# One encoder layer step on eight Trainium2 cores: q by blocks of 32 tokens, the MLP norm factored out, interleaved output units and one spread of the last roots

## The chip, the cores and the metric

The kernel runs as one program on the 8 cores of one Trainium2 chip. The cores exchange nothing: each takes 256 of the 2048 prompt tokens and 4 of the 32 sample tokens. The metric is device time in microseconds (us) of the slowest core, as the median of several runs.

## What is computed

The reference is one layer of a hybrid encoder in fp32 (model width 1024), cut here to what matters:

```python
h = x + merge(pool_branch(n), attention(n), gates(n)) @ w_out        # n = rmsnorm(x) * g_mix
h = h + square(relu((rmsnorm(h) * g_mlp) @ w_up)) @ w_down           # w_up 1024x4096, w_down 4096x1024
y = rmsnorm(h) * g_final                                             # rmsnorm(h) = h / sqrt(mean(h*h) + 1e-6)
# attention: 8 query heads of 64 in 2 groups of 4, each group with one key/value head; chunks of 64 tokens,
# a token reads its own chunk and the one before; a learned sink per head joins the softmax
```

Other outputs are the rotated keys, the values and the pooling inputs of the newest tokens.

## The kernel before, in words

Everything is feature-major: a tile is 128 features by N = 260 tokens of the core (256 prompt, 4 sample; 352 with halo and history for keys and values), 8 such tiles to the width of 1024. The matmuls are a split fp32: each weight tile and each activation is cut into a rounded high part and a low rest (fp32r), and a product is three matmuls of 260 columns, high by high, high by low, low by high (`three`, L358 to L362). A **unit** is one output tile of 128 features over 8 row tiles, so 24 matmuls. The list `UNITS` (L65 to L72) fixes the order: 6 head units (q, k, v), then unit 6 on: gate, pool inputs `xp`, gates `gp` and `ga`, the `ao` units (attention up-projection and pooling), 8 `out` units, 32 `up` units, and 8 `down` products of 4 units each.

Each engine walks this list by its own program, with semaphores between them. SP loads a unit's weights (512 KB) into one of 7 raw buffers. ScalarE (ACT) copies them to the high part (`split_high`, five units ahead), VectorE (DVE) subtracts for the low part (`split_low`, four ahead, recorded at the helper's line L743), TensorE (PE) multiplies into one of 4 PSUM banks, and DVE takes the bank out. `step(u)` on ACT (L641) and DVE (L852 on) is what each does after unit u.

Attention is woven into units 12 to 21. For chunk c, PE multiplies scores after unit `SCORES_AT[c]`, DVE takes row maxima (`row_max`, L795), ACT the exponentials (`exps`, L611), DVE divides in the next unit (`norm_probs`, L807), PE transposes the probabilities after `PROBS_AT[c]`, ACT copies them out, PE multiplies by the values after `VALUES_AT[c]`, and ACT and DVE split the result into `attH` and `attL`. The scores of a chunk wait for the exponentials of the chunk before, since they share a bank. A row of scores is a token and a head: q lies in `qbuf` as token, then head (`qbuf[:, :, i]` is written with a stride of 4 elements, L784). GpSimd (POOL) meanwhile multiplies q and k by the rotation angles and makes the pooling sums.

The first three `out` units are grouped (`out_group`, L425): their first six row tiles, then the last two of each, as the last merged tiles come late. After each, DVE adds x to give `h` and ACT and DVE split `h` times the gain into `nH`, `nL`, which unit `up 0` multiplies; each row tile of it waits for its `nL` (L416). The squares of h are summed by DVE, then by one PE product after `up 1` (L532). ACT takes the root (L581), DVE inverts (L773), and each `up` unit's relu multiplies by the inverse root `rms_h` (L875).

At the end the last `down` sum is added in two halves (L880), ACT squares them (L591), PE sums the squares per token (L541), ACT takes roots (L593), DVE inverts them (L930), and PE spreads them over the partitions into two PSUM tiles (L549): VectorE scales six tiles of y from the first, and ACT copies the second to SBUF for GpSimd to scale two (L1000). Five DMAs write y.

## Time and profile before

| | us |
|---|---|
| median of 3 runs (338.92 to 339.47) | 339.33 |
| the profiled execution, own time | 337.8 |
| its span, slowest core (cores 335.4 to 336.1) | 336.1 |
| PE busy (97% of the span) | 325.9 |
| DVE busy (66%) | 220.8 |
| ACT busy (52%) | 176.2 |
| POOL busy (14%) | 45.4 |

The span runs from the first to the last instruction of the slowest core, here core 3; the execution's own time has 1.7 us around it. Busy times of engines lie beside each other. The page cuts the span into 40 slices, and PEclk is the granted TensorE clock in tenths of full speed:

```profile
PE   8999999999999999999999999999999999999983
DVE  1795999988578979758666666777445444444302
ACT  4784835676545657567555555555344344434100
PEclk9988999999999998899899999999999999999995
```

### The profile page before, as it was taken

To read this page: it belongs to the slowest core of one execution; us is meant where nothing else is said; L and a number is where in the kernel's file an instruction comes from. 1 tells how busy PE (TensorE), PEld (TensorE's weight loads), DVE (VectorE), ACT (ScalarE), POOL (GpSimd) and SP (SyncE) were. 2 spreads that over 40 slices of the span, in tenths; PEclk is the share of its full clock that TensorE was granted. 3 is DMA by queue.
4 is the path that set the end of the run, shared out by engine and by line. 5 is a ranking of instruction groups with operands and counts; after the bars stand their busy time and mean duration, and the time that the engine had idled before them with its cause. 6 is when DMAs were issued, how large, how long until landed. Compare 5 with 4: busy or idle time off the path is not lost.

```text
span 336.1 us, 6386 instructions; the slowest of 8 cores (335.4 to 336.1 us)
## 1 busy us (share of the span) xinstructions
PE 325.9 (97%) x2611; PEld 320.9 (95%) x2611; DVE 220.8 (66%) x340; ACT 176.2 (52%) x319; POOL 45.4 (14%) x63
## 2 busy tenths in 40 slices
PE   8999999999999999999999999999999999999983
PEld 8899999898999999999999999999999999999983
DVE  1795999988578979758666666777445444444302
ACT  4784835676545657567555555555344344434100
POOL 0000699994200000000000000000000000000001
PEclk9988999999999998899899999999999999999995
DMA  7999766433357667638645555565555655530004
GB/s 173 299 337 311 203 192 209 136 101 103 105 185 200 224 197 213 180 117 238 202 149 177 188 182 185 187 189 189 187 189 180 194 176 179 162 112 2 0 0 129
DMA packets 19229, 57.84 MB, mean 172 GB/s; under 512 B 2944, under 2 KB 4960, under 8 KB 19200
## 3 DMA queue, kind: packets, MB, share of 16 engines
q1 hardware_dynamic: 17568, 56.19, 53.9%
q10 hardware_dynamic: 1632, 1.24, 1.4%
q8 instruction: 21, 0.34, 0.4%
q14 instruction: 8, 0.07, 0.1%
HBM read 56.13 MB, written 1.39 MB: 171 GB/s over the span
## 4 chain that ended last, share of the span: by engine, by line
PE 78%; DVE 8%; issue 6%; ACT 4%; DMA 2%; ACTq 1%; POOLq 0%; SPq 0%
PE prod L360 23%; PE prod L361 23%; PE prod L362 23%; DVE wsplit L743 3%; DMA head_raw<-head 2%; DVE qbuf L784 1%; ACT pr L616 1%; ACT wsplit L556 1%; PE prod L380 1%; PE prod L385 1%; PE prod L388 1%; PE rest L380 1%; PE rest L385 1%; PE rest L388 1%; DVE pr L813 1%
## 5 line engine op out<-in xcount | busy, mean ns | idle before, releaser
L556 ACT ACTIVATE wsplit<-raw 128x1024 fp32r<-128x1024 f32 (+1 forms) x100 | 102.9, 1033 | 90.0 <-PE prod L362 89.1
L743 DVE TENSOR_TENSOR wsplit<-raw,wsplit 128x1024 fp32r<-128x1024 f32 (+1 forms) x100 | 121.0, 1211 | 29.8 <-PE prod L362 29.8
L360 PE MATMUL prod<-nH,wsplit 128*128 128x260 f32 (+1 forms) x408 | 118.1, 290 | 0.0
L361 PE MATMUL prod<-nL,wsplit 128*128 128x260 f32 (+1 forms) x408 | 116.5, 286 | 0.0
L362 PE MATMUL prod<-nH,wsplit 128*128 128x260 f32 (+1 forms) x408 | 115.9, 284 | 0.0
L360 PEld LDWEIGHTS prod<-nH,wsplit 128*128 128x128 f32 x408 | 77.8, 191 | 0.7
L362 PEld LDWEIGHTS prod<-nH,wsplit 128*128 128x128 f32 x408 | 78.0, 191 | 0.0
L361 PEld LDWEIGHTS prod<-nL,wsplit 128*128 128x128 f32 x408 | 77.9, 191 | 0.0
L360 PE MATMUL prod<-hidH,wsplit 128*128 128x260 f32 x256 | 72.4, 283 | 0.0
L362 PE MATMUL prod<-hidH,wsplit 128*128 128x260 f32 x256 | 72.4, 283 | 0.0
L361 PE MATMUL prod<-hidL,wsplit 128*128 128x260 f32 x256 | 72.1, 282 | 0.0
L360 PEld LDWEIGHTS prod<-hidH,wsplit 128*128 128x128 f32 x256 | 48.2, 188 | 0.0
L362 PEld LDWEIGHTS prod<-hidH,wsplit 128*128 128x128 f32 x256 | 48.1, 188 | 0.0
L361 PEld LDWEIGHTS prod<-hidL,wsplit 128*128 128x128 f32 x256 | 48.1, 188 | 0.0
L1000 POOL TENSOR_TENSOR hT<-hT,rms_f 128x520 f32<-128x520 f32 x1 | 1.3, 1280 | 242.9 <-ACT rms_f L556 242.9
L875 DVE SCALAR_TENSOR_TENSOR relu<-prod,rms_h 128x260 f32<-128x260 f32 x32 | 13.7, 428 | 18.6 <-PE prod L362 18.6
L362 PE MATMUL prod<-midH,wsplit 128*128 128x260 f32 x64 | 18.7, 293 | 0.0
L360 PE MATMUL prod<-midH,wsplit 128*128 128x260 f32 x64 | 18.7, 293 | 0.0
L361 PE MATMUL prod<-midL,wsplit 128*128 128x260 f32 x64 | 18.7, 292 | 0.0
L743 DVE TENSOR_TENSOR hidL<-relu,hidH 128x260 fp32r<-128x260 f32 x32 | 13.7, 429 | 7.4 <-ACT relu L677 7.4
L880 DVE TENSOR_TENSOR hT<-hT,prod 128x260 f32<-128x260 f32 (+2 forms) x9 | 3.5, 394 | 21.9 <-PE prod L362 21.9
L576 ACT ACTIVATE sq<-hT 128x260 f32<-128x260 f32 x15 | 6.2, 413 | 15.7 <-DVE hT L880 15.7
(146 smaller groups left out, 413.5 us busy)
## 6 DMA issues: line engine op xcount, KB each, us to landing
raw<-weights SPq DMA_DIRECT2D x92, 512.0 KB, 3.8
head_raw<-head SPq DMA_DIRECT2D x7, 384.0 KB, 12.3
raw<-weights SPq DMA_DIRECT2D x8, 320.0 KB, 2.8
xT<-x ACTq DMA_DIRECT2D x4, 176.0 KB, 8.8
xT<-x SPq DMA_DIRECT2D x4, 176.0 KB, 12.5
y<-hT SPq DMA_DIRECT2D x2, 260.0 KB, 3.2
head_raw<-head SPq DMA_DIRECT2D x2, 192.0 KB, 4.4
rope<-tables SPq DMA_DIRECT2D x1, 352.0 KB, 15.2
```

Of the source, the lines that this page charges most:

```text
L360: nc.tensor.matmul(out, wh, high, start=first, stop=False)
L361: nc.tensor.matmul(out, wh, low, start=False, stop=False)
L362: return nc.tensor.matmul(out, wl, high, start=False, stop=last)
L380: nc.tensor.matmul(bank(*PRODUCTS[u]), weight(u, 0), nH[:, k, columns(u)], start=first, stop=False)
L385: nc.tensor.matmul(bank(*PRODUCTS[u]), weight(u, 1), nH[:, k, columns(u)], start=False, stop=False)
L388: ins = nc.tensor.matmul(bank(*PRODUCTS[u]), weight(u, 0), nL[:, k, columns(u)], start=False, stop=last)
L556: return nc.scalar.activation(out, in_, ACT.Copy, scale=scale)
L576: nc.scalar.activation(sq[:, k, :], hT[:, k, :], ACT.Square).then_inc(s_sq.sem, 1)
L616: nc.scalar.activation(pr[0:rows, c % 2, i * w:(i + 1) * w], score[0:rows, i * KV // n, at:at + w], ACT.Exp, bias=negm[0:rows, i:i + 1], s ...
L743: return tt(out, x, f(high), ALU.subtract)
L875: stt(out=relu[:, m % 2, :], in0=bank(kind, m), scalar=0.0, in1=rms_h[:, :], op0=ALU.max, op1=ALU.mult).then_inc(s_relu.sem, 1)
L880: tt(hT[:, m, cols], hT[:, m, cols], bank(kind, m)[:, cols], ALU.add).then_inc(s_down.sem, 1)
```

## The change

- **q by 32 tokens.** `qbuf` is laid out in blocks of 32 tokens, in each block head by head, so a rotated q is written in runs of 32 elements; the 4 sample tokens of all heads get an addition of their own. Rows of scores and the sinks follow, and `attH`, `attL` are written in runs of 32.
- **Attention order.** Chunk 0's probabilities are transposed after unit 15 (was 14) and its values multiplied after 16 (was 15). In DVE's step the row maxima of a chunk come ahead of `attn_low` of another.
- **Output units.** `out_units` walks `OUT_ORDER`: a unit's first six row tiles lie between two ends (last two row tiles) of other units, and units 6 and 7 end one after the other.
- **MLP norm factored out.** relu no longer multiplies by `rms_h`. As relu(s a) squared is s squared times relu(a) squared, the `down` sum is multiplied by the inverted mean square `inv_h`, which DVE makes in step `up 3` (L789 to L790 of the new file); ACT's root of the MLP norm goes. Each `down` addition becomes a multiplication and an addition that waits for it.
- **The end.** One spread instead of two, all of y scaled by VectorE in five pieces, none by GpSimd; the DMAs are issued by SP and ACT in turn. PE multiplies 8 and 4 products that nobody reads (`keep_awake`) into a free bank, ahead of the last square sums and behind them.

```diff
@@ -94,15 +94,18 @@
 SCORES_AT = [12, 14, 15, 17, 18]
-PROBS_AT = [14, 16, 18, 19, 20]
-VALUES_AT = [15, 17, 19, 20, 21]
+PROBS_AT = [15, 16, 18, 19, 20]
+VALUES_AT = [16, 17, 19, 20, 21]
 POOLED_AT = [13, 15, 18, 20]
 VALUES_TURNED_AT = 8
 ROTATE_AT = {7: [0, 1], 8: [2], 9: [3, 4]}
-OUT_GROUP, OUT_TAIL = 3, 2
+OUT_TAIL = 2
+OUT_ORDER = [(0, 0), (1, 0), (2, 0), (0, 1), (3, 0), (1, 1), (4, 0), (2, 1), (3, 1), (5, 0), (4, 1), (6, 0), (5, 1), (7, 0),
+             (6, 1), (7, 1)]
+INVERT_H_AT = 3
 HALVES = [(0, P), (P, N)]
...
@@ -110,9 +113,13 @@
 GROUPS_AT = [0, P, N - P]
-SCALED = [(0, 2, "vector"), (2, 4, "vector"), (5, 7, "gpsimd"), (4, 5, "vector"), (7, 8, "vector")]
+SCALED = [(0, 1), (1, 3), (3, 5), (5, 7), (7, 8)]
+
+KEEP_AWAKE = [8, 4]
 WARM_UP = 14
+
+BLOCK = P // NJ
 PARTNERS = [(p + ROT // 2) % ROT if p < ROT else p for p in range(32)]
...
         at_head_raw = top[0]
         merged = own("merged", [P, 2, N])
-        qbuf = own("qbuf", [P, N, NJ])
+        qbuf = own("qbuf", [P, NJ * N])
...
         def pool_up(m):
             return (mixed, turned)[m % 2][:, 0:N]
+        def mixed_rows(c):
+
+            if c == CHUNKS:
+                return mixed[:, 0:NJ * OWN].rearrange("p (j n) -> p j n", j=NJ)
+            return mixed[:, 0:NJ * CH].rearrange("p (r j n) -> p r j n", r=2, j=NJ)
+
+        def heads_apart(tile, c):
+            if c == CHUNKS:
+                return tile[:, :, MAIN:N]
+            return tile[:, :, c * CH:(c + 1) * CH].rearrange("p j (r n) -> p r j n", r=2)
+
...
                 if hi >= nk:
                     ins.then_inc(s_unit.sem, 1)
-            def out_group():
-                units = range(UNIT["out", 0, 0], UNIT["out", OUT_GROUP, 0])
-                for u in units:
-                    begin_unit(u)
-                    row_tiles(u, 0, KD - OUT_TAIL)
-                for u in units:
-                    row_tiles(u, KD - OUT_TAIL, KD)
+            def out_units():
+                for m, end in OUT_ORDER:
+                    u = UNIT["out", m, 0]
+                    if not end:
+                        begin_unit(u)
+                    row_tiles(u, *((KD - OUT_TAIL, KD) if end else (0, KD - OUT_TAIL)))
+
+            def keep_awake(gap):
+
+                u = len(UNITS) - 1
+                for _ in range(KEEP_AWAKE[gap]):
+                    nc.tensor.matmul(prod[0][:, 0:N], split_of(u, 0)[:, 0:P], hidH[:, 0, :], start=True, stop=True)
             def sum_squares(kind, rhs):
...
                     for i in range(len(GROUPS_AT)):
                         nc.tensor.matmul(token_sums[:, i:i + 1], acc[:, group_columns(i)], ones[:, 0:1], start=True, stop=False)
+            keep_awake(0)
             for i in range(len(GROUPS_AT)):
                 if i < len(HALVES):
                     pe.wait_ge(*s_sq.at("last", i))
@@ -542,13 +564,13 @@
             ins.then_inc(s_ft.sem, 1)
+            keep_awake(1)
             pe.wait_ge(*s_ftinv.at())
-            for wide in (rms_wide, rms_wide_again):
-                for i, at in enumerate(GROUPS_AT):
-                    first = at if i < 2 else HALVES[1][0] + P
-                    ins = nc.tensor.matmul(wide[:, first:at + P], rms_t[:, i:i + 1].to_broadcast([P, P]),
-                                           ident[:, first - at:P], start=True, stop=True)
-                ins.then_inc(s_wide.sem, 1)
+            for i, at in enumerate(GROUPS_AT):
+                first = at if i < 2 else HALVES[1][0] + P
+                ins = nc.tensor.matmul(rms_wide[:, first:at + P], rms_t[:, i:i + 1].to_broadcast([P, P]),
+                                       ident[:, first - at:P], start=True, stop=True)
+            ins.then_inc(s_wide.sem, 1)
         @block.scalar
         def _(act):
...
             def attn_high(c):
                 act.wait_ge(*s_pv.at(c))
-                w = OWN if c == CHUNKS else CH
-                copy(attH[:, :, c * CH:c * CH + w].rearrange("p j n -> p n j"),
-                     mixed[:, 0:NJ * w].rearrange("p (n j) -> p n j", j=NJ)).then_inc(s_aH.sem, 1)
+                copy(heads_apart(attH, c), mixed_rows(c)).then_inc(s_aH.sem, 1)
             def pooled_high(g):
                 act.wait_ge(*s_p.at(g))
...
                         act.wait_ge(*s_h.at(m))
                         gained_high("h", m)
                     square("h", m)
-                if (kind, m) == ("up", 0):
-                    root("h")
                 if kind == "up":
-
                     act.wait_ge(*s_relu.at(m))
                     nc.scalar.activation(hidH[:, m, :], relu[:, m % 2, :], ACT.Square).then_inc(s_fH.sem, 1)
                     nc.scalar.activation(relu[:, m % 2, :], relu[:, m % 2, :], ACT.Square).then_inc(s_fS.sem, 1)
...
                     dve.wait_ge(*s_acc.at(kind, k - 1))
                     tt(acc[:, 0:N], acc[:, 0:N], sq[:, k, :], ALU.add).then_inc(s_acc.sem, 1)
-            def invert(kind):
-                r = {"x": rms_x, "h": rms_h}[kind][:, :]
-                dve.wait_ge(*s_root.at(kind))
-                nc.vector.reciprocal(r, r).then_inc(s_r.sem, 1)
+            def invert_x():
+                dve.wait_ge(*s_root.at("x"))
+                nc.vector.reciprocal(rms_x[:, :], rms_x[:, :]).then_inc(s_r.sem, 1)
+
+            def invert_mean_square_h():
+                dve.wait_ge(*s_sum.at("h"))
+                link(nc.vector.tensor_scalar(inv_h[:, :], squares_sum[:, 0:N], 1.0 / D, EPS, op0=ALU.mult, op1=ALU.add))
+                nc.vector.reciprocal(inv_h[:, :], inv_h[:, :]).then_inc(s_inv_h.sem, 1)
             def bring_partners(i):
...
                 dve.wait_ge(*s_turn.at(i))
-                tt(kT[:, :] if i == NJ else qbuf[:, :, i], q, pair, ALU.add).then_inc(s_rot.sem, 1)
+                if i == NJ:
+                    tt(kT[:, :], q, pair, ALU.add).then_inc(s_rot.sem, 1)
+                    return
+                by_block = lambda t: t[:, 0:MAIN].rearrange("p (b n) -> p b n", n=BLOCK)
+                tt(q_blocks[:, :, i, :], by_block(q), by_block(pair), ALU.add).then_inc(s_rot.sem, 1)
+                if i == NJ - 1:
+                    tt(q_sample, qk_raw[:, 0:NJ, MAIN:N], partner[:, 0:NJ, MAIN:N], ALU.add)
             def scale_rope():
...
                 kind, m, part = UNITS[u]
                 if kind == "ao":
                     gate_pool(m)
-                if (kind, m) == ("up", 0):
-                    split_low(u + LOW_AHEAD)
-                    invert("h")
-                    dve.wait_ge(*s_r.at("h"))
                 dve.wait_ge(*s_unit.at(u))
                 if kind == "xp":
                     xp_out(m)
...
                     if m == KD - 1:
                         gained_low("h", m)
                 if kind == "up":
-                    stt(out=relu[:, m % 2, :], in0=bank(kind, m), scalar=0.0, in1=rms_h[:, :], op0=ALU.max,
-                        op1=ALU.mult).then_inc(s_relu.sem, 1)
+                    nc.vector.tensor_scalar(relu[:, m % 2, :], bank(kind, m), 0.0, None, ALU.max).then_inc(s_relu.sem, 1)
                 if kind == "down" and part == QUARTERS - 1:
                     parts = [slice(0, N)] if m < KD - 1 else [half_columns(half) for half in range(len(HALVES))]
+                    if m == 0:
+                        dve.wait_ge(*s_inv_h.at())
                     for cols in parts:
-                        tt(hT[:, m, cols], hT[:, m, cols], bank(kind, m)[:, cols], ALU.add).then_inc(s_down.sem, 1)
+                        link(tt(relu[:, m % 2, cols], bank(kind, m)[:, cols], inv_h[:, cols], ALU.mult))
+                        tt(hT[:, m, cols], hT[:, m, cols], relu[:, m % 2, cols], ALU.add).then_inc(s_down.sem, 1)
                 for c in range(CHUNKS + 1):
                     if u == SCORES_AT[c] + 1:
                         norm_probs(c)
                 for c in range(CHUNKS + 1):
+                    if u == SCORES_AT[c]:
+                        row_max(c)
+                for c in range(CHUNKS + 1):
                     if u == VALUES_AT[c]:
                         attn_low(c)
-                    if u == SCORES_AT[c]:
-                        row_max(c)
-                if u + LOW_AHEAD < len(UNITS) and u != UNIT["up", 0, 0]:
+                if u + LOW_AHEAD < len(UNITS):
                     split_low(u + LOW_AHEAD)
                 if kind == "out":
                     if m < KD - 1:
...
                 if kind == "up":
                     dve.wait_ge(*s_fS.at(m))
                     low(hidL[:, m, :], relu[:, m % 2, :], hidH[:, m, :]).then_inc(s_fL.sem, 1)
+                if (kind, m) == ("up", INVERT_H_AT):
+                    invert_mean_square_h()
                 if kind == "down" and part == QUARTERS - 1 and m < KD - 1:
...
                 step(u)
             dve.wait_ge(*s_ftroot.at())
             nc.vector.reciprocal(rms_t[:, :], rms_t[:, :]).then_inc(s_ftinv.sem, 1)
-            dve.wait_ge(*s_wide.at(0))
-            for i, (lo, hi, eng) in enumerate(SCALED):
-                if eng == "vector" and hi < KD:
+            dve.wait_ge(*s_wide.at())
+            for i, (lo, hi) in enumerate(SCALED):
+                if hi < KD:
                     dve.wait_ge(*s_yg.at(hi - 1))
                     out = hT[:, lo:hi, :]
-                    tt(out, out, rms_wide.unsqueeze(1).to_broadcast([P, hi - lo, N]), ALU.mult).then_inc(s_y[eng].sem, 1)
-                elif eng == "vector":
+                    tt(out, out, rms_wide.unsqueeze(1).to_broadcast([P, hi - lo, N]), ALU.mult).then_inc(s_y.sem, 1)
+                else:
                     out = hT[:, lo, :]
                     stt(out=out, in0=out, scalar=g_fin[:, lo:hi], in1=rms_wide, op0=ALU.mult,
-                        op1=ALU.mult).then_inc(s_y[eng].sem, 1)
+                        op1=ALU.mult).then_inc(s_y.sem, 1)
         @block.gpsimd
         def _(pool):
...
                 if g >= 1:
                     pooled_low(g - 1)
             pooled_low(G - 1)
-            pool.wait_ge(*s_wide_copied.at())
-            for i, (lo, hi, eng) in enumerate(SCALED):
-                if eng == "gpsimd":
-                    pool.wait_ge(*s_yg.at(hi - 1))
-                    out = hT[:, lo:hi, :]
-                    tt(out, out, rms_f[:, :].unsqueeze(1).to_broadcast([P, hi - lo, N]), ALU.mult).then_inc(s_y[eng].sem, 1)
 def sample_order(core):
```

How PE's order moves at the last two output units (TensorE, the `out` to `up` border; `prod` with a number is a PSUM bank, `mid` the merged activation, `nH` that of the MLP). Before:

```order
944 L362 MATMUL prod2<-midH_76,wsplit_59 128x260
945 L360 MATMUL prod2<-midH_76,wsplit_59 128x260
946 L361 MATMUL prod2<-midL_77,wsplit_59 128x260
947 L362 MATMUL prod2<-midH_76,wsplit_59 128x260
948 L360 MATMUL prod2<-midH_76,wsplit_59 128x260
949 L361 MATMUL prod2<-midL_77,wsplit_59 128x260
950 L362 MATMUL prod2<-midH_76,wsplit_59 128x260
951 L360 MATMUL prod3<-nH_49,wsplit_59 128x260 [waits gained_low,h_added,weights_low]
```

After:

```order
937 L381 MATMUL prod2<-midL_76,wsplit_58 128x260
938 L382 MATMUL prod2<-midH_75,wsplit_58 128x260
939 L380 MATMUL prod1<-midH_75,wsplit_58 128x260
940 L381 MATMUL prod1<-midL_76,wsplit_58 128x260
941 L382 MATMUL prod1<-midH_75,wsplit_58 128x260
942 L380 MATMUL prod1<-midH_75,wsplit_58 128x260
943 L381 MATMUL prod1<-midL_76,wsplit_58 128x260
944 L382 MATMUL prod1<-midH_75,wsplit_58 128x260
945 L380 MATMUL prod2<-midH_75,wsplit_58 128x260
946 L381 MATMUL prod2<-midL_76,wsplit_58 128x260
947 L382 MATMUL prod2<-midH_75,wsplit_58 128x260
```

Unit 6 (bank 1) used to end 24 matmuls ahead of unit 7's end; now it ends six ahead.

VectorE in the step after unit 17 (`L743`/`L756` the split helper, `columns` the small softmax tiles). Before:

```order
79 L743 TENSOR_TENSOR wsplit<-raw,wsplit 128x1024 [waits weights_high]
80 L865 TENSOR_TENSOR gate_p<-prod,rms_x 128x260 [waits unit_multiplied]
81 L743 TENSOR_TENSOR attL<-rest,attH 128x64x4 [waits attn_high]
82 L803 TENSOR_REDUCE columns<-rest 128x4 [waits scores]
83 L804 SCALAR_TENSOR_TENSOR columns<-columns,nsink 128x4 [waits vec_chain]
84 L805 TENSOR_TENSOR columns<-columns,nsink 128x4 [waits vec_chain]
```

After:

```order
80 L756 TENSOR_TENSOR wsplit<-raw,wsplit 128x1024 [waits weights_high]
81 L881 TENSOR_TENSOR gate_p<-prod,rms_x 128x260 [waits unit_multiplied]
82 L826 TENSOR_REDUCE columns<-rest 128x4 [waits scores]
83 L827 SCALAR_TENSOR_TENSOR columns<-columns,nsink 128x4 [waits vec_chain]
84 L828 TENSOR_TENSOR columns<-columns,nsink 128x4 [waits vec_chain]
85 L756 TENSOR_TENSOR attL<-rest,attH 128x2x4x32 [waits attn_high]
```

The maxima no longer stand behind `attL`, which waits for ACT.

ScalarE at the end. Before:

```order
295 L591 ACTIVATE sq<-hT 128x128 [waits unit_multiplied,down_added]
296 L591 ACTIVATE sq<-hT 128x132 [waits down_added]
297 L593 ACTIVATE rms_t<-rest,eps 128x3 [waits token_squares_summed]
298 L556 ACTIVATE rms_f<-rest 128x260 [waits roots_widened]
299 L725 DMA y<-hT 128x520 [waits y_normed_gpsimd]
```

After:

```order
293 L612 ACTIVATE sq<-hT 128x128 [waits unit_multiplied,down_added]
294 L612 ACTIVATE sq<-hT 128x132 [waits down_added]
295 L614 ACT_TABLE_LOAD
296 L614 ACTIVATE rms_t<-rest,eps 128x3 [waits token_squares_summed]
297 L738 DMA y<-hT 128x520 [waits y_normed] x2
```

The table load of the square root stood ahead of the MLP norm's root (L581); with that root gone it stands between the last squares and the last root.

## Rows read from the trace of the kernel before

**Rows 1.** The page, part 1: busy us (share of the span) xinstructions.

```profile
PE 325.9 (97%) x2611; PEld 320.9 (95%) x2611; DVE 220.8 (66%) x340; ACT 176.2 (52%) x319; POOL 45.4 (14%) x63
```

**Rows 2.** Timeline of PE: start us, us, engine line op tiles [idle before <-releaser].

```profile
58.18 0.28 PE L361 MATMUL prod<-nL,wsplit 128*128 128x260 f32 x1
58.30 0.28 PE L362 MATMUL prod<-nH,wsplit 128*128 128x260 f32 x1
59.23 0.66 PE L486 MATMUL rest<-cst,pr 128*128 128x128 f32 x4 [0.65 <-DVE pr L813]
```

**Rows 3.** Timeline of PE, some 17 us later.

```profile
76.69 0.24 PE L463 MATMUL rest<-kT,qbuf 64*16 64x32 f32 x4 [0.55 <-ACT columns L618]
```

**Rows 4.** Timeline of POOL at the rotation of q and k.

```profile
47.77 1.93 POOL L969 TENSOR_TENSOR qk_raw<-qk_raw,rope 128x352 f32<-128x352 f32 x1
```

**Rows 5.** Timeline of DVE at the same place.

```profile
48.81 1.39 DVE L784 TENSOR_TENSOR qbuf<-qk_raw,partner 128x260 f32<-128x260 f32 x1
50.03 0.51 DVE L784 TENSOR_TENSOR kT<-qk_raw,partner 128x352 f32<-128x352 f32 x1
```

**Rows 6.** Timeline of DVE ahead of the third chunk's row maxima.

```profile
73.36 0.63 DVE L743 TENSOR_TENSOR attL<-rest,attH 128x256 fp32r<-128x256 f32 x1 [1.00 <-ACT attH L556]
```

**Rows 7.** Busy time by stretch: from:to length, busy (x) of each engine, PEclk, DMA, GB/s.

```profile
60.00:68.00 8.00, 8.00 (x71) 7.23 (x72) 7.69 (x15) 4.96 (x18) 7.50 (x13) 1.00 0.41 125
121.60:125.60 4.00, 4.00 (x35) 4.00 (x35) 3.95 (x7) 3.88 (x7) 0.00 (x0) 1.00 0.66 198
125.60:140.70 15.10, 15.10 (x115) 15.10 (x114) 12.86 (x24) 9.87 (x18) 0.00 (x0) 0.81 0.74 226
142.00:147.40 5.40, 5.40 (x46) 5.34 (x45) 2.65 (x2) 2.77 (x3) 0.00 (x0) 1.00 0.61 194
147.40:155.60 8.20, 8.20 (x71) 8.20 (x70) 7.37 (x14) 7.37 (x14) 0.00 (x0) 1.00 0.35 95
155.60:170.70 15.10, 15.10 (x115) 15.10 (x115) 9.87 (x16) 7.84 (x15) 0.00 (x0) 0.81 0.72 221
```

**Rows 8.** Timeline of PE, last output unit, inside the first late slow stretch.

```profile
138.04 0.30 PE L362 MATMUL prod<-midH,wsplit 128*128 128x260 f32 x1
138.17 0.30 PE L360 MATMUL prod<-midH,wsplit 128*128 128x260 f32 x1
```

**Rows 9.** Timeline of DVE in the output units: two h additions, then the last unit.

```profile
125.83 0.42 DVE L871 TENSOR_TENSOR hT<-xT,prod 128x260 f32<-128x260 f32 x1
...
128.03 0.43 DVE L871 TENSOR_TENSOR hT<-xT,prod 128x260 f32<-128x260 f32 x1
...
138.78 0.42 DVE L871 TENSOR_TENSOR hT<-xT,prod 128x260 f32<-128x260 f32 x1 [0.80 <-PE prod L362]
139.84 0.49 DVE L752 SCALAR_TENSOR_TENSOR nL<-hT,vec,nH 128x260 fp32r<-128x260 f32 x1 [0.64 <-ACT nH L556]
```

**Rows 10.** Timeline of the end, core 3, all engines.

```profile
325.70 0.49 DVE L880 TENSOR_TENSOR hT<-hT,prod 128x128 f32<-128x128 f32 x2 [10.37 <-PE prod L362]
326.11 0.51 ACT L591 ACTIVATE sq<-hT 128x128 f32<-128x128 f32 x2 [11.33 <-DVE hT L880]
...
327.34 0.26 ACT L593 ACTIVATE rms_t<-rest,eps 128x3 f32<-128x3 f32 x1 [0.72 <-PE rest L541]
...
327.86 2.72 PE L549 MATMUL rest<-cst,rms_t 128*128 128x128 f32 x12 [0.56 <-DVE rms_t L930]
329.34 1.64 DVE L936 TENSOR_TENSOR hT<-hT,rest 128x520 f32<-128x520 f32 x3 [1.53 <-PE rest L549]
...
331.09 1.28 POOL L1000 TENSOR_TENSOR hT<-hT,rms_f 128x520 f32<-128x520 f32 x1 [242.89 <-ACT rms_f L556]
```

**Rows 11.** Timeline of PE at the same place on core 7.

```profile
328.05 1.50 PE L549 MATMUL rest<-cst,rms_t 128*128 128x128 f32 x12 [0.56 <-DVE rms_t L930]
```

**Rows 12.** Timeline of ScalarE ahead of the MLP norm's root.

```profile
143.03 1.28 ACT L581 ACT_TABLE_LOAD   x1
145.18 0.48 ACT L581 ACTIVATE rms_h<-rest,eps 128x260 f32<-128x260 f32 x1 [0.87 <-PE rest L436]
```

58 lines of the change are left out of this document (26 added, 32 removed).

## The prediction

> **What bounds the kernel now.** I read the page's busy times first: PE is busy for 325.9 of 336.1 us [rows 1], so a gain has to be a wait of PE, a slower clock of PE, or work outside its long run. Then I looked at each in turn, in PE's timeline, in the windows, and in the timeline of the end.
>
> Waits: between unit 12 and the last product PE waits twice. A product starts every 0.12 us; behind the one at 58.30 the transposes of the first probabilities start only at 59.23, behind a DVE division, 0.8 us late [rows 2]. At 76.69 the sample's scores wait 0.55 us for exponentials [rows 3].
>
> Clock: PE stays on the level of 2.4 GHz, but in two late stretches of some 15.1 us the granted clock is 0.81 [rows 7], and a product then takes 0.133 us [rows 8] instead of 0.12 [rows 2]. A stretch holds 15.1 / 0.133 = 113 products, so it costs 113 x 0.0133 = 1.5 us. Ahead of the first, DVE and ACT were busy for 3.95 and 3.88 of 4.0 us beside a full PE; between the two is a lull, 2.65 and 2.77 of 5.4 us, since the whole MLP step waits for the root and its inverse; then they catch up, 7.37 each of 8.2 us, and the second stretch begins at 155.6 [rows 7].
>
> End: squares at 326.11 to 326.62, root at 327.34, spread at 327.86, first piece of y at 329.34, last piece (GpSimd) done at 332.37 [rows 10].
>
> **The change part by part.** The sum is made against the profiled execution's own time, 337.8 us (span 336.1 and 1.7 around it), which lies 1.5 below the median of 339.33.
>
> *Attention: -0.9 (-0.3 to -1.5).* Chunk 0's transposes come a unit later (24 x 0.12 = 2.9 us), so the 0.8 us wait goes. The maxima no longer stand behind `attL`, for which DVE idled 1.00 us and worked 0.63 [rows 6]; the exponentials for which PE waited 0.55 us start by up to 1.6 us sooner, so that wait goes as well. That is the far end, -1.35, with little besides. But what is late next is DVE: busy 7.69 of 8 us there [rows 7], it makes the maxima of chunk 1, and the scores of chunk 2 wait for their exponentials; PE, now 0.8 us early, waits there. What DVE itself gains is small. The strided q addition looks like 1.39 us, but GpSimd's multiplication from 47.77 ends at 49.70 and the addition 0.50 us later, at 50.20 [rows 4, 5]: the two exclude each other, and 0.9 of the 1.39 is that wait, which stays. In runs, 352 columns take 0.51 us [rows 5], so 260 take some 0.4 with their start, 0.3 at best: 0.1 to 0.2 us for each of four q, and as much for each `attL` (0.63 [rows 6] against a contiguous 0.42 [rows 9]). DVE gains about 0.6 us before the first maxima, and PE keeps that and part of the second wait. I take -0.9, nearer to what DVE gains than to the whole of both waits; the near end is -0.3, if DVE's delay simply moves.
>
> *Output units and up 0: +0.7 (0 to +1.0).* Every unit's products are the same; only the last two ends matter. DVE's work per output unit repeats after 128.03 - 125.83 = 2.2 us [rows 9]. Unit 6 now ends 6 products ahead of unit 7, not 24. From the end of unit 6: DVE starts after 0.15 us and is through at 2.35; then the addition of unit 7, ACT's copy, and `nL`, which took 138.78 to 140.33, 1.55 us [rows 9], so 3.9. PE reaches row tile 7 of `up 0` after 6 + 21 products, 3.25 us: a wait of 0.65, and 0.3 if the clock is 0.81 then. The banks and weight splits of the other units have 2 us or more to spare, because an end and a beginning now alternate.
>
> *The MLP norm.* relu's product with `rms_h` becomes a plain maximum of the same size: 0. The lull and the catch-up go, because relu of `up 0` needs no root any more. PE never waited for them [rows 1, 7], so this is worth nothing but its effect on the clock. The inverse mean square in step `up 3`, a scaling beside the reciprocal that was there before, lies in units in which DVE is a third idle (busy 9.87 of 15.1 us [rows 7]), with banks four deep: 0. The extra multiplication per `down` product hides behind the next product's four units, except in the last one: the two halves took 0.49 us together [rows 10]; now four instructions of 0.28 each, two of them waiting for the one before, take 1.1, so the squares end 0.65 us later (+0.5 to +0.8).
>
> *The table load: +0.55.* It took 1.28 us before the MLP root, beside work [rows 12]. Now it starts when the last squares end, and ACT had to wait only 0.72 us there for the sums [rows 10]: 1.28 - 0.72 = 0.55. More could hide behind the row: the load ended at 144.31 and the next instruction of ACT began at 145.18, so up to 0.87 us of a pause after it would not show; a rival below has that. The Trainium skill (ScalarE: Activation LUTs, What ACT_TABLE_LOAD costs) counts some 1.38 us of drain besides the load; by that figure the sum would be 1.4 higher.
>
> *The spread: -0.6 (0 to -0.7).* On core 3 the clock has fallen to 1.2 GHz before it, and the two copies take 2.72 us; on core 7 it has not, and they take 1.50 [rows 10, 11]. One copy, which is all that the first piece of y waits for, differs by 0.6 us. The 8 and 4 idle products bridge the waits for squares and root, 0.96 and 0.48 us long, though the root now leaves PE idle for some 1 us. I count on the high clock; four cores had it anyway and gain nothing here.
>
> *y: -0.4 (0 to -0.8).* VectorE now scales all tiles from PSUM: about 0.33 + 3 x 0.62 + 0.45 = 2.6 us after the spread, where GpSimd was done 3.0 us after it [rows 10]. The first piece is half as large as before and leaves 0.3 us sooner after the spread. I take the middle of the two, 0.4; nothing, if the transfers of the eight cores set the end.
>
> Sum without the clock's stretches: -0.9 + 0.7 + 0.65 + 0.55 - 0.6 - 0.4 = 0.0.
>
> *The slow stretches: -1.5 (0 or -3.0).* The first should stay: ends 1 to 4 now come at 2.9, 2.9 and 0.7 us, 2.2 us of DVE work each, so DVE and ACT fill up again from end 2 on, some 5 us later than before. The second followed the catch-up, and there is none: `up` units in their steady run leave DVE and ACT at 9.87 and 7.84 of 15.1 us [rows 7]. One stretch less: -1.5.
>
> So 337.8 - 1.5 = 336.3 for the profiled execution, and 339.33 - 1.5 = **337.8** for the median.
>
> **Rivals.** *The stretches stay, 0.22: 339.3.* The Trainium skill (TensorE: Matmul & The Clock Gate, Part 1: The HAM clock gate) describes a current limiter that takes a die to 13/16 of the clock when three of its cores run dense matmuls and holds it as long as they do; by that rule the other engines' order would change nothing. The trace speaks half against it: PE is as dense from 171 to 325 us as before, at a clock of 1.00. For it: the stretches are at the same instants on all cores, and that the catch-up brought the second on is only an order in time. Then the sum is 0.0, and the time stays.
>
> *Both late stretches go, 0.13: 336.3.* The output units' work is spread more evenly. Against it: units 2 and 3 still end 0.7 us apart.
>
> *A pause behind the table load, 0.1: 338.7.* The load's 1.28 us would be followed by up to the 0.87 us that the row at 143.03 can't exclude [rows 12], all of it on the path: +0.9 on the forecast.
>
> *Slower: a further stretch, 0.1: 340.8.* The output units' work now runs right into the MLP's, without the lull of 142.0 to 147.4 [rows 7], in which DVE and ACT were half idle. If it was this lull that kept the second stretch from following the first at once, the clock falls once more: +1.5 on a sum of 0.0. It decides from the point where DVE and ACT are still as full at the end of the first late stretch as they were ahead of it (3.95 and 3.88 of 4 us); after unit 7 their backlog is one step, so I think it is gone by `up 2`.
>
> **How the numbers follow.** Forecast 0.45, rivals 0.22, 0.13, 0.1 and 0.1. 0.2% is 0.7 us, about what a measurement of this kernel can tell from no change. The other terms add up to about 0.7 us either way. Faster by over 0.7 us: most of the forecast (0.39), all of both stretches gone (0.13), part of the others (0.06): 0.58. Within it: the rest of the forecast, half of the pause, most of the stretches staying: 0.26. Slower: 0.16. The range reaches from both stretches gone with a little more, 335.9, to stretches staying with their unknowns against, 340.0.
>
> **What would show it.** PE's waits at 59.2 and 76.7 gone, and a shorter one at the scores of chunk 2 (62 to 64 us); a wait of PE of 0.3 to 0.7 us at the seventh or eighth row tile of `up 0`; one stretch of 0.81 after 120 us, beginning around 130; no catch-up of DVE and ACT in the first `up` units; at the end, a table load right behind the squares, a root about 1.2 us later behind the last product than now, and a spread of one copy in about 0.75 us. The forecast is wrong if the granted clock shows two or more late stretches, if PE idles over 1 us at `up 0`, or if the spread starts over 4 us after the last product.

## The result, and the profile after

The changed kernel takes 340.2 us (median of 20 runs), the kernel before takes 338.75 on the same chip: ratio 1.0049, interval 1.0036 to 1.0062. It is slower by half a per cent; 337.8 was predicted. The profiled execution took 340.28 us, 2.5 more than the one of before. Some executions in the experiments below show two cores or more at a mean clock of 0.81 to 0.91 and take 4 to 11% longer; the times and ratios leave them out. The first line of the changed kernel's page, and its part 1:

```profile
span 338.5 us, 6406 instructions; the slowest of 8 cores (334.9 to 338.5 us)
...
PE 327.4 (97%) x2617; PEld 321.7 (95%) x2617; DVE 224.7 (66%) x352; ACT 174.6 (52%) x317; POOL 43.6 (13%) x62
```

PE is busy 1.5 us longer than in [rows 1], with 12 idle products more and one spread less. The cores, which ended within 0.7 us of one another before, are 3.6 us apart:

```profile
core 0: 334.9 us, clock 0.973
core 1: 336.2 us, clock 0.972
core 2: 337.7 us, clock 0.964
core 3: 338.5 us, clock 0.964
core 4: 337.3 us, clock 0.973
core 5: 337.0 us, clock 0.972
core 6: 336.7 us, clock 0.976
core 7: 336.6 us, clock 0.977
```

**The slow stretches.** Windows of core 3, the slowest (length, then busy time and count of PE, PEld, DVE, ACT, POOL, then PEclk, DMA share, GB/s):

```profile
118.50:133.60 15.10, 15.10 (x116) 15.10 (x115) 11.36 (x19) 8.59 (x15) 0.00 (x0) 0.81 0.56 175
139.50:154.60 15.10, 14.59 (x108) 14.29 (x107) 10.63 (x18) 8.93 (x17) 0.00 (x0) 0.81 0.62 201
```

of core 0:

```profile
131.20:146.30 15.10, 14.73 (x109) 14.43 (x108) 12.72 (x22) 9.57 (x18) 0.00 (x0) 0.81 0.65 204
155.60:170.70 15.10, 15.10 (x128) 15.10 (x127) 11.02 (x17) 8.90 (x17) 0.00 (x0) 1.00 0.61 177
```

of core 4:

```profile
117.40:126.40 9.00, 9.00 (x70) 9.00 (x69) 5.72 (x9) 3.84 (x7) 0.00 (x0) 0.81 0.56 178
133.00:143.20 10.20, 9.84 (x74) 9.62 (x73) 8.79 (x17) 6.80 (x12) 0.00 (x0) 0.81 0.71 207
```

and of core 6:

```profile
130.60:142.40 11.80, 11.44 (x86) 11.22 (x85) 10.34 (x20) 8.01 (x14) 0.00 (x0) 0.81 0.64 215
```

The stretch that began at 155.6 [rows 7] is gone on every core, and cores 0, 1, 6 and 7 have one late stretch, from 131, as predicted. But cores 2 to 5 have another one at 117 to 118, some 4 us after the first product of the output units and ahead of the end of any of them, with DVE at 11.36 of 15.1 us on core 3. The stretches go by pairs of cores (0 with 1, 2 with 3, 4 with 5, 6 with 7), in both traces. The late slow time per core falls from 29.8 to 19.1 us in the mean of the eight, but cores 2 and 3 keep 30.2 us, as before, and the slowest core sets the time.

**The waits.** PE's timeline at the scores of chunk 2, and at row tile 7 of `up 0`:

```profile
62.42 0.60 PE L507 MATMUL rest<-cst,pr 128*128 128x128 f32 x4
63.83 0.72 PE L490 MATMUL rest<-kT,qbuf 64*128 64x128 f32 x8 [0.81 <-ACT columns L636]
...
141.20 0.30 PE L382 MATMUL prod<-nH,wsplit 128*128 128x260 f32 x1
142.01 0.42 PE L380 MATMUL prod<-nH,wsplit 128*128 128x260 f32 x1 [0.51 <-DVE nL L765]
```

The waits of [rows 2, 3] are gone, and these two have come: 0.81 us at chunk 2, and at `up 0` a distance of 0.81 us where the clock's 0.133 would stand.

**The end**, core 3 (the last product whose result is used starts at 326.63; rows of before: [rows 10]):

```profile
327.79 0.77 ACT L612 ACTIVATE sq<-hT 128x128 f32<-128x128 f32 x2 [11.19 <-DVE hT L898]
327.91 0.30 DVE L898 TENSOR_TENSOR hT<-hT,relu 128x132 f32<-128x132 f32 x1
328.15 1.06 PE L563 MATMUL rest<-ones,sq 128*128 128x1 f32 x6 [0.28 <-ACT sq L612]
328.57 1.28 ACT L614 ACT_TABLE_LOAD   x1
329.08 0.72 PE L456 MATMUL prod<-hidH,wsplit 128*128 128x260 f32 x4
329.87 0.26 ACT L614 ACTIVATE rms_t<-rest,eps 128x3 f32<-128x3 f32 x1
330.16 0.18 DVE L951 RECIPROCAL rms_t<-rms_t 128x3 f32<-128x3 f32 x1 [1.95 <-ACT rms_t L614]
330.39 0.83 PE L571 MATMUL rest<-cst,rms_t 128*128 128x128 f32 x6 [0.59 <-DVE rms_t L951]
331.26 2.24 DVE L957 TENSOR_TENSOR hT<-hT,rest 128x260 f32<-128x260 f32 x4 [0.92 <-PE rest L571]
331.71 2.55 SPq L372 DMA_DIRECT2D y<-hT  x3
```

The table load starts as the last squares end (328.56), and the root follows 0.02 us behind it. VectorE scales y at the predicted pace, but from the first y operation to the end of core 3 it is 7.2 us (338.5 - 331.26), against 6.8 before (336.1 - 329.34) [rows 10], where 0.4 less was expected.

### The profile page after: what moved, and what is told of

Read it like the earlier page. It is cut to its first block, busy times and chain, and to the rows that moved or that the text cites. A ratio compares the mean times of both kernels' runs of the same rounds, so it can differ in the third digit from the quotient of the medians.

```text
span 338.5 us, 6406 instructions; the slowest of 8 cores (334.9 to 338.5 us)
## 1 busy us (share of the span) xinstructions
PE 327.4 (97%) x2617; PEld 321.7 (95%) x2617; DVE 224.7 (66%) x352; ACT 174.6 (52%) x317; POOL 43.6 (13%) x62
## 3 DMA queue, kind: packets, MB, share of 16 engines
HBM read 56.13 MB, written 1.39 MB: 170 GB/s over the span
## 4 chain that ended last, share of the span: by engine, by line
PE 81%; DVE 9%; DMA 4%; ACT 3%; ACTq 1%; issue 1%; DVEq 0%
PE prod L380 25%; PE prod L382 24%; PE prod L381 24%; DMA xT<-x 4%; DVE wsplit L756 3%; DVE qbuf L805 1%; ACT pr L634 1%; PE prod L400 1%; PE prod L408 1%; PE prod L405 1%; PE rest L521 1%; PE rest L408 1%; ACT wsplit L578 1%; PE rest L400 1%; PE rest L405 1%
## 5 line engine op out<-in xcount | busy, mean ns | idle before, releaser
L756 DVE TENSOR_TENSOR wsplit<-raw,wsplit 128x1024 fp32r<-128x1024 f32 (+1 forms) x100 | 120.3, 1204 | 27.0 <-PE prod L382 27.0
L891 DVE TENSOR_SCALAR relu<-prod 128x260 f32<-128x260 f32 x32 | 13.6, 427 | 21.0 <-PE prod L382 21.0
L756 DVE TENSOR_TENSOR hidL<-relu,hidH 128x260 fp32r<-128x260 f32 x32 | 13.7, 429 | 6.9 <-ACT relu L690 6.9
L897 DVE TENSOR_TENSOR relu<-prod,inv_h 128x260 f32<-128x260 f32 (+2 forms) x9 | 3.6, 398 | 21.4 <-PE prod L382 21.4
L756 DVE TENSOR_TENSOR head_split<-head_raw,head_split 128x768 fp32r<-128x768 f32 (+1 forms) x9 | 7.8, 871 | 9.7 <-ACT head_split L578 9.7
```

Source lines behind the costliest of these rows:

```text
L756: return tt(out, x, f(high), ALU.subtract)
L891: nc.vector.tensor_scalar(relu[:, m % 2, :], bank(kind, m), 0.0, None, ALU.max).then_inc(s_relu.sem, 1)
L897: link(tt(relu[:, m % 2, cols], bank(kind, m)[:, cols], inv_h[:, cols], ALU.mult))
```

## The experiments

These kernels ran on five chips on which no profiled execution had a stretch at 0.81: the kernel before takes 333.2 to 333.5 us there. That is the better ground, since only the stages remain. The table puts all of them together. The stages are means over the eight cores of one trace each, in us: `up 0` to `down 0` (first product to first product), last product to root, root to first scaling of y, that to the end, and from the first to the last packet of y. The clock of the products from `up 0` to `down 0` is 1.00 in all of them. Among kernels with the same end the last two columns scatter (y to end 7.66 to 8.25 us with the changed one's, 6.43 to 7.12 with that of before), so small differences there say nothing. Three of the expectations (unused tile, early table, order of before) reckon from a ratio of 1.0049, but the changed kernel is at 1.0119 here: their ratios all miss, and the stages decide. What they expected of the stretches is left open, as none came.

| kernel | ratio (interval) | up 0 to down 0 | last product to root | root to y | y to end | y packets |
|---|---|---|---|---|---|---|
| before, 32 bytes unused | 1.0007 (0.9996 to 1.0019) | 92.61 | 2.06 | 1.63 | 7.02 | 3.7 |
| changed, again | 1.0119 (1.0105 to 1.0133) | 94.41 | 3.24 | 1.52 | 7.88 | 5.1 |
| before + attention | 0.9991 (0.9976 to 1.0006) | 92.59 | 2.05 | 1.60 | 7.12 | 3.7 |
| before + norm | 1.0039 (1.0025 to 1.0052) | 92.59 | 3.23 | 1.78 | 6.43 | 3.5 |
| before + end | 1.0041 (1.0025 to 1.0057) | 92.59 | 2.05 | 1.40 | 7.96 | 5.1 |
| before, rms_f moved | 1.003 (1.0017 to 1.0043) | 93.45 | 2.05 | 1.67 | 6.78 | 3.6 |
| changed + unused tile | 1.0093 (1.0078 to 1.0108) | 93.58 | 3.24 | 1.43 | 7.66 | 4.8 |
| changed, table early | 1.0092 (1.0078 to 1.0107) | 94.42 | 2.62 | 1.39 | 8.25 | 5.2 |
| changed, order of before | 1.0086 (1.0073 to 1.0099) | 93.44 | 3.23 | 1.49 | 7.66 | 4.9 |
| changed, y by SP alone | 1.0108 (1.0093 to 1.0123) | 94.41 | 3.24 | 1.47 | 7.31 | 4.5 |
| before, odd cuts | 1.0028 (1.0019 to 1.0037) | 92.59 | 2.05 | 1.46 | 7.66 | 4.7 |
| changed, even cuts | 1.0068 (1.0052 to 1.0084) | 94.41 | 3.24 | 1.51 | 6.35 | 3.3 |
| changed, cuts 16 bytes lower | 1.0044 (1.0028 to 1.006) | 94.41 | 3.23 | 1.46 | 5.69 | 3.4 |
| changed, all four mended | 0.9976 (0.9964 to 0.9987) | 92.59 | 2.61 | 1.40 | 6.54 | 3.3 |
| best | 0.9968 (0.9956 to 0.998) | 92.60 | 2.05 | 1.39 | 6.18 | 3.2 |
| best, cuts 16 bytes lower | 1.001 (0.9998 to 1.0023) | 92.60 | 2.05 | 1.39 | 8.02 | 4.8 |

**The changed kernel again**, no edit.

> The changed kernel once more, beside its parts on one chip. Theory A (the loss is fixed work on the path, whatever the clock does): its ratio to the kernel before is 1.005 to 1.010 whether stretches of clock 0.81 occur or not; without any, 336.5 us against 333.4. Theory B (the loss of 1.5 us measured first came from the stretches that fell differently on the cores): without stretches the two kernels are within 0.2%.

337.2 us, ratio 1.0119. Theory B falls: without any stretch the loss is larger, 4.0 us by the ratio, so the stages themselves lose it. (Theory A expected at most 1.010.)

**An unused tile, and a shift of 32 bytes.** The change drops the tile `rms_f`, so that all that stands behind it in SBUF moves 1056 bytes down. In the changed kernel a tile of that size goes back in; the kernel before gets 32 bytes.

```diff
-        rms_x, inv_h = own("rms_x", [P, XC]), own("inv_h", [P, N])
+        rms_x, inv_h, unused = own("rms_x", [P, XC]), own("inv_h", [P, N]), own("unused", [P, N])
```

> The changed kernel with one unused SBUF tile of 260 columns (1040 bytes, 1056 with its rounding), so that the weight tiles and all later tiles lie where they lay before. Theory placement: the product pitch of 0.1211 us in the up units on six of eight cores comes from the weight tiles having moved by 1056 bytes (start at 32 instead of 0 modulo 64); here it is 0.1200 on all cores, up 0 to down 0 is 0.8 to 1.0 us shorter on those cores, and the time falls by 0.5 to 1.0 us to about 1.002 of before. Rival: the pitch is a state of the matmul queue that the change in the order of work brings on; then it is 0.1211 on most cores here too, and the time stays at 1.005.

```diff
         rms_t = own("rms_t", [P, len(GROUPS_AT)])
+        unused = own("unused", [P, 8])
```

> The kernel before with an unused tile of 32 bytes ahead of the raw weights, so that raw, weight and later tiles start at 32 modulo 64 where it was 0. Theory placement: the product pitch in the up units goes from 0.1200 to 0.1211 on some or all cores, and the time rises by 0.5 to 1.0 us (ratio 1.002 to 1.003). Rival: placement has no part in it; pitch 0.1200 and ratio 1.000.

**The tile `rms_f` behind all others**, in the kernel before, with no instruction changed:

```diff
-        rms_x, rms_h, rms_f = own("rms_x", [P, XC]), own("rms_h", [P, N]), own("rms_f", [P, N])
+        rms_x, rms_h = own("rms_x", [P, XC]), own("rms_h", [P, N])
...
+        top[0] = max(top[0], end_hidden)
+        rms_f = own("rms_f", [P, N])
```

> The kernel before with the tile rms_f placed behind all others in SBUF; no instruction changes, but every tile behind it (raw, wsplit, relu, hT, hidden) stands 1056 bytes lower, as in the changed kernel. Theory G (where the tiles stand sets the pitch of the products): products at 0.1211 us in the up units instead of 0.1200, up 0 to down 0 0.8 to 0.9 us longer, ratio 1.002 to 1.0035. Rival H (the pitch comes from the relu pair and relu's new operands in the changed kernel, and its extra tile only happens to help): pitch 0.1200 and ratio 0.9993 to 1.0007.

Windows of 66 us of `up` products, core 3 (length, PE busy and count, PEclk, DMA share, GB/s). The kernel before with 32 bytes more:

```profile
160.00:226.00 66.00, 66.00 (x552) 1.00 0.63 184
```

with `rms_f` moved:

```profile
160.00:226.00 66.00, 66.00 (x547) 1.00 0.55 185
```

the changed kernel:

```profile
160.00:226.00 66.00, 66.00 (x548) 1.00 0.62 184
```

and that with the unused tile:

```profile
160.00:226.00 66.00, 66.00 (x552) 1.00 0.59 186
```

PE is never idle and the clock is 1.00 in all four; yet 4 or 5 products fewer fit in the same time where the tiles have moved. From the starts of the products, their pitch (the time from one start to the next) is 0.1200 us against 0.1211; over the 768 products in the stage that is 0.85 us. Theory G holds: moving the tiles by 1056 bytes is enough, with no instruction changed, and 32 bytes are not, against what was expected of them. But placement is not the whole rule. In the first trace of the changed kernel six cores show 0.1211 and cores 0 and 2 show 0.1200, with the same placement; core 0:

```profile
160.00:226.00 66.00, 66.00 (x552) 1.00 0.60 185
```

What differs on these two cores is open. Only the `up` units and, less, the attention units show it; output and `down` units keep their pitch (0.1196 in `down`).

**The output units in the order of before**, all else as in the changed kernel:

```diff
-OUT_ORDER = [(0, 0), (1, 0), (2, 0), (0, 1), (3, 0), (1, 1), (4, 0), (2, 1), (3, 1), (5, 0), (4, 1), (6, 0), (5, 1), (7, 0),
-             (6, 1), (7, 1)]
+OUT_ORDER = [(0, 0), (1, 0), (2, 0), (0, 1), (1, 1), (2, 1)] + [(m, end) for m in range(3, 8) for end in range(2)]
```

> The changed kernel with the output units in the order of before (three grouped, then one by one). Theory order: the wait of 0.55 to 0.7 us at row tile 7 of up 0 goes, the slow stretch after 115 us starts again at about 126 on all cores, and the cores' spans lie within 1 us of each other instead of 3.6; time -0.5 to -1.5 us (ratio 1.000 to 1.0035). Rival: the spread between the cores comes from elsewhere, as the slow stretches begin anywhere once the catch-up is gone; then only the wait goes, and the ratio is 1.003 to 1.005 with spans as far apart as in the changed kernel.

The stage is 0.97 us shorter. PE at `up 0` in the changed kernel with the unused tile (clock 1.00):

```profile
138.20 0.28 PE L382 MATMUL prod<-nH,wsplit 128*128 128x260 f32 x1
139.21 0.39 PE L380 MATMUL prod<-nH,wsplit 128*128 128x260 f32 x1 [0.72 <-DVE nL L765]
```

A distance of 1.01 us where 0.12 would stand, so the wait costs 0.9; with the order of before there is none. At the clock of 0.81 it was 0.7 (0.81 - 0.133).

**The root's table ahead of the last down unit**, so that the tail has no load:

```diff
                         gain_y(m)
+                        if m == KD - 2:
+                            nc.scalar.activation(warm[:, 1:2], eps, ACT.Sqrt)
```

> The changed kernel with one tiny square root on ScalarE behind the second last down product, so that the table load runs there beside the products. Theory table: the root follows the last squares by 0.7 to 0.8 us instead of 1.3, last product to first piece of y is 0.5 us shorter on every core, and the time falls by 0.5 us (ratio 1.0035). Rival: the y transfers of the eight cores set the end; then the first piece comes sooner, but the time stays at 1.005.

Timeline of that kernel, core 3:

```profile
322.87 0.77 ACT L612 ACTIVATE sq<-hT 128x128 f32<-128x128 f32 x2 [9.67 <-DVE hT L900]
...
324.34 0.26 ACT L614 ACTIVATE rms_t<-rest,eps 128x3 f32<-128x3 f32 x1 [0.69 <-PE rest L563]
```

The root comes 0.70 us behind the squares (324.34 - 323.64), not 1.31 (329.87 - 328.56). So the load costs 0.62 us in the tail (3.24 - 2.62). The rest of what is added there, 2.62 - 2.06 = 0.56, goes to VectorE's extra operations: the new end alone adds nothing to this stage (2.05), and the norm alone adds the whole (3.23), as two of the next runs show.

**One part at a time, put into the kernel before.** Attention (q by blocks, `PROBS_AT`, `VALUES_AT`, low part behind the maxima), with the lines of the diff on `qbuf`, `mixed` and `heads_apart`:

> The kernel before with the attention part alone (q in blocks of 32 tokens, attH and attL in order, probabilities one unit later, low part behind the next maximum). My theory: the attention units are 0.3 to 0.45 us shorter and nothing else moves, so ratio 0.9987 to 0.9991. Rival: the move of DVE and ACT work into later units (the wait of 0.7 us at the scores of chunk 2) eats the gain: ratio 1.000 to 1.001.

The attention units go from 39.23 to 38.96 us, 0.27 shorter, and nothing else moves by more than 0.1. The ratio alone can't tell this from no change; the stage can. The waits of 0.65 and 0.55 us are gone here too, and nearly all of them is back at the scores of chunk 2 (core 3):

```profile
61.77 0.72 PE L480 MATMUL rest<-kT,qbuf 64*128 64x128 f32 x8 [1.15 <-ACT columns L629]
```

The end: `keep_awake`, one spread, `SCALED` and the two queues of the changed kernel:

```diff
-SCALED = [(0, 2, "vector"), (2, 4, "vector"), (5, 7, "gpsimd"), (4, 5, "vector"), (7, 8, "vector")]
+SCALED = [(0, 1), (1, 3), (3, 5), (5, 7), (7, 8)]
+KEEP_AWAKE = [8, 4]
```

> The kernel before with the new end alone: 12 small matmuls that keep TensorE busy, roots spread once, all of y scaled by VectorE, y written by the SP and ACT queues in turn. MLP norm and output units as before. The table load is done at up 0 here, so it isn't in the tail. Theory C (the y writes are slow because two queues write at once): last product to first y 0.3 us shorter than before, first y to end 7.6 to 8.2 us instead of 7.0, ratio 1.001 to 1.003. Rival D (the y writes were slow in the changed kernel because of something earlier, such as the cores' standing in step): first y to end about 7.0 us, ratio 0.999.

Root to y is 0.23 shorter, and y to end 0.94 longer. The norm: plain relu, inverse mean square after `up 3`, multiply and add in `down`:

> The kernel before with the MLP norm factored out alone (relu without the norm, 1/mean square on VectorE after up 3, multiply and add in the down units; no root of h, so the root table is loaded in the tail). Order of the output units, attention and end as before. From the tail of the changed kernel: last product to root 3.24 instead of 2.06 us, so ratio 1.0035 (0.65 us of VectorE and about 0.55 of the table load); the wait of 0.9 us at up 0 doesn't come, since the output units stand as before. Rival: the two extra VectorE operations in each down unit or the missing stall at up 0 change the product stages as well, by over 0.3 us.

The product stages don't move (92.59); last product to root grows by 1.17 us.

**What makes the y writes slow.** First one queue for all five pieces (`i % 2 == 0` in SP's loop becomes `True`, `i % 2 == 1` in ACT's `False`):

> The changed kernel with all five y writes issued by SP (one queue) instead of SP and ACT in turn. Theory C: the DMA engines move 350 to 380 GB/s again as in the kernel before, instead of 150 to 250, and first y to end falls from 7.3 to 8.2 us to 6.6 to 7.0, ratio 0.6 to 1.0 us under that of the changed kernel beside it. Rival D: GB/s stays at 150 to 250 with one queue too, and the end gains nothing, or loses 0.3 us by serial issue.

7.31 us in that stage, 0.6 less than the changed kernel and 0.35 under the lowest with the same end; 4.5 us of packets remain. Two queues are a small part at most, and theory C as the cause falls. Then the cuts, in the kernel before and in the changed one:

```diff
-SCALED = [(0, 2, "vector"), (2, 4, "vector"), (5, 7, "gpsimd"), (4, 5, "vector"), (7, 8, "vector")]
+SCALED = [(0, 1, "vector"), (1, 3, "vector"), (5, 7, "gpsimd"), (3, 5, "vector"), (7, 8, "vector")]
```

> The kernel before with y cut at tiles 1, 3, 5, 7 (as in the changed kernel) instead of 2, 4, 5, 7; engines, queues and spread as before. A row of y in memory is 8 tiles of 1040 bytes; cuts at 2 and 4 tiles (2080, 4160) are whole multiples of 32 bytes, cuts at 1 and 3 tiles (1040, 3120) are not. Theory E (the cuts make the writes slow): a y packet's mean time rises, the time from its first to its last y packet goes from 3.3 to 4.0 us up to 4.3 to 5.5, and the kernel is 0.6 to 1.0 us slower, ratio 1.002 to 1.003. Theory F (it is the time at which all eight cores' writes meet, or VectorE's pace, and not the cuts): within 0.2 us of before, ratio 0.9995 to 1.0007.

```diff
-SCALED = [(0, 1), (1, 3), (3, 5), (5, 7), (7, 8)]
+SCALED = [(0, 2), (2, 4), (4, 6), (6, 7), (7, 8)]
```

> The changed kernel with y cut at tiles 2, 4, 6, 7 instead of 1, 3, 5, 7, nothing else. Theory E: first to last y packet 3.3 to 4.0 us instead of 4.2 to 5.5, time 0.6 to 1.0 us under the changed kernel's 1.0119 ratio, that is 1.009 to 1.010, though the first y write starts 0.2 us later. Theory F: the packets stay slow, ratio 1.011 to 1.013.

Both moves go the way that theory E says; the second is larger than expected (ratio 1.0068, not 1.009 to 1.010). A row of y is 8 tiles of 1040 bytes, so an odd number of tiles ends off a multiple of 32 bytes, and an even number on one. To separate the place of a cut from the sizes of the pieces, each cut moves by four columns, in the changed kernel onto multiples of 32 bytes, in the best one (below) three of four off them; ACT's issues change as SP's do:

```diff
+        def y_part(t, lo, hi):
+            before = lambda k: k * N - (4 if 0 < k < KD else 0)
+            return t[:, :, :].rearrange("p k n -> p (k n)")[:, before(lo):before(hi)]
...
-                    sp.dma_start(y[:, lo:hi, :], hT[:, lo:hi, :]).then_inc(y_out, 16)
+                    sp.dma_start(y_part(y, lo, hi), y_part(hT, lo, hi)).then_inc(y_out, 16)
```

> The changed kernel with each of the four cuts of y moved by four columns (16 bytes) down, to 1024, 3104, 5184 and 7264 bytes of a row's 8320: the same five pieces in the same order by the same queues, but every cut is a multiple of 32 bytes. Theory E1 (a cut off the 32 bytes makes the writes slow): first to last y packet 3.0 to 3.5 us as with cuts at 2, 4, 6, 7 instead of 5.1, ratio 1.0062 to 1.0075 instead of 1.0119. Theory E2 (it is the sizes and order of the pieces: a small one first and last, pairs between): 4.4 to 5.2 us, ratio 1.011 to 1.013.

> The best kernel so far (cuts at 2080, 4160, 6240, 7280 bytes, of which 7280 is no multiple of 32) with each cut four columns down: 2064, 4144, 6224 and 7264. Now three of the four are off the 32 bytes. Theory E1: first to last y packet rises from 3.2 to 4.0 or more, ratio 0.998 to 1.000. Theory E2: it stays at 3.0 to 3.5 us and 0.9968.

What the DMA engines of core 4 moved in 40 slices of 0.35 us from 322 us on; the changed kernel:

```profile
GB/s 0 0 0 0 0 0 0 0 0 0 0 0 0 0 0 0 0 261 161 368 380 357 315 214 226 232 149 169 143 45 21 3 0 0 0 0 0 0 23 0
```

and with its cuts 16 bytes lower:

```profile
GB/s 0 0 0 0 0 0 0 0 0 0 0 0 0 0 0 0 0 0 41 319 169 374 398 386 392 404 326 233 0 0 0 0 0 23 0 0 0 0 0 0
```

The first 1.5 us are alike; then the rate falls to 140 to 230 with cuts off the 32 bytes and stays near 390 with cuts on them. Theory E1 holds in both directions: 2.2 us less from first y to end in the one, 1.8 more in the other. Both ratios moved further than expected (1.0044 and 1.001, where 1.0062 to 1.0075 and 0.998 to 1.000 were).

**All four mended** in the changed kernel (unused tile, order of before, early table, even cuts):

> The changed kernel with all four causes mended: an unused tile keeps the placement, the output units in the order of before, the root table loaded ahead of the last down unit, y cut at tiles 2, 4, 6, 7. If the four are the whole loss (ratio 1.0119 without stretches; -0.85, -0.9, -0.65 and -1.4 us), it is 333.6 us less 0 to 0.3, ratio 1.000 to 1.0015, above the best kernel by the 0.65 us of VectorE's two extra operations at the end. If it is over 1.003, a cause is missing.

0.9976, under the expected 1.000 to 1.0015: no cause of the loss is missing, but the sizes put on the four were together 0.8 to 1.3 us too small. **The best kernel** is the one of before with attention part and end, and even cuts:

```diff
-SCALED = [(0, 2, "vector"), (2, 4, "vector"), (5, 7, "gpsimd"), (4, 5, "vector"), (7, 8, "vector")]
+SCALED = [(0, 2), (2, 4), (4, 6), (6, 7), (7, 8)]
+KEEP_AWAKE = [8, 4]
```

> The kernel before with the attention part and the new end (12 small matmuls, one spread, VectorE scaling, two queues), y cut at tiles 2, 4, 6, 7; MLP norm and output units as before. By the sum of stages: attention 0.3 us shorter, last product to y 0.25 us shorter; with theory E y to end is 7.0 us as before: 332.8 against 333.4, ratio 0.998 to 0.9985. With theory F y to end is 7.9 us, ratio 1.001 to 1.0025.

332.1 us, ratio 0.9968 (0.9956 to 0.998), faster than the kernel before and the changed one. It has neither the extra operations nor the moved tiles, and the table load stays at `up 0`.

## Why the prediction was wrong

*Sum without the stretches: predicted 0.0, measured +4.0* (ratio 1.0119 of 333.5; its interval is 3.5 to 4.4 us). By its terms:

- Attention, -0.9: it was -0.3, the near end. As written, what DVE doesn't gain comes back as a wait at chunk 2's scores (1.15 us with the attention part alone); I gave too much weight to the waits that vanish.
- Output units and `up 0`, +0.7: right in place and cause, but too small: 0.65 us of wait was forecast at full clock and 0.3 at 0.81, and it was 0.9 and 0.7.
- The norm's extra operations, +0.65, and the table load, +0.55: 0.56 and 0.62. The pause of a rival didn't come: the root starts 0.02 us behind the load. The Trainium skill (ScalarE: Activation LUTs, What ACT_TABLE_LOAD costs) counts a drain of some 1.38 us besides; this case's rows show 1.28 us of load and no pause on either side of it.
- Spread, -0.6: -0.1 to -0.2. The bridge works (0.83 us for six matmuls), but four cores had the high clock anyway.
- **y, -0.4: it was +0.9.** This is the first failed step, and of the terms it is the one furthest off. The prediction took the engines' pace and said "nothing, if the transfers of the eight cores set the end"; it never asked what a new cut does to a transfer.
- **No term at all for the pitch**: +0.85. "Every unit's products are the same" counts instructions; the tile that was dropped moves their operands. This is the second failed step.

These terms, -0.3 + 0.9 + 0.56 + 0.62 - 0.1 + 0.9 + 0.85, give 3.4; the means of the eight cores' spans differ by 3.5 us between the traces of the first two rows. What the ratio has above that isn't assigned. In the changed kernel's trace the slowest core is core 2, 0.9 us after the next: its granted clock was 0.52 from 11.5 to 15.0 us, in the first units, where core 3's was 1.00; there it fell some 1.9 us behind. Other executions have other slowest cores.

*The slow stretches, -1.5.* The mechanism went half as forecast: without the catch-up the stretch at 155.6 is gone on all cores. But four cores had a new one at 117 to 118, of which the rivals only had the place right behind the first. The prediction read the stretches from core 3 alone; in the trace of before they have 15.1 us on cores 0 to 3, 15.4 and 12.4 on 4 and 5, 18.7 and 12.4 on 6 and 7, and it is pairs of cores that share them. This is the third failed step: a stretch less on most cores isn't one less on the slowest, and there the term was 0.

How much the stretches gave back can be worked out in part. By means over the eight cores the changed kernel loses 1.1 us in the first two traces and 3.5 in the two without stretches. Of the 2.4 us between, 1.65 lie ahead of `down 0` and 0.7 between first y and end. Late slow time fell by 29.8 - 19.1 = 10.7 us per core; at 0.0133 of 0.133 us per product that is 1.1 us. Cores 0 and 2 didn't pay the 0.85 for the pitch, 0.2 in the mean, and the wait at `up 0` cost 0.2 less. That is 1.5 of the 1.65. The 0.7 at the end fits cores that arrive at y up to 3.1 us apart and so write less at once (in the later trace seven of the eight are within 0.8), but no run shows it. Why the new stretch came, and why on cores 2 to 5, is open.

The Trainium skill (TensorE: Matmul & The Clock Gate, Part 1: The HAM clock gate) has a die at 13/16 for as long as three of its cores run dense matmuls; the level agrees (0.81). Against the rest of it, the stretches end after 9.0 to 18.7 us with PE as dense as before, differ between cores of one die (0 and 1 against 2 and 3), and are absent in the 16 traces of the experiments, with PE as busy (96 to 97% of the span).

## What to carry to other kernels

When a tensor is written in pieces, cut it where the byte offset within the row is a multiple of 32; to move it added no instruction here, and was worth 2 us, with all eight cores writing. When a change drops or adds a tile, put an unused one of the same size in its place before judging the change, so that placement is not measured with it. Read a slow stretch on every core before counting on its end: the slowest core sets the time. And price the transfers at the end of a kernel like any other term.
